# Means of squares in four column quarters, last output weights packed four to a slot, and moved steps in a two-block transformer kernel

## The chip, the cores and the metric

One core of one Trainium2 chip runs the whole program in one launch. The metric is the device time of the kernel in microseconds (us), the median of several executions. Engines are named as the profile names them: PE is TensorE (matmul), DVE is VectorE, ACT is ScalarE, POOL is GpSimd, SP issues the weight DMAs.

## What is computed

Sequence 512, width 1024, batch 1. Two layers of a first block, then one layer of a second block. Cut to what matters here:

```python
for l in range(2):                       # first block
    h = rms_norm(x, g_pre_mix[l]); z = h @ w_in[l]        # k, v, q, conv parts, two gates
    q, k = partial_rope(q), partial_rope(k)               # first 16 of 64 columns are rotated
    mix = (sigmoid(ga) * (band_attention(q, k, v) @ w_attn) + sigmoid(gb) * (conv @ w_conv)) @ w_out[l]
    x = x + rms_norm(mix, g_post_mix[l])
    h = rms_norm(x, g_pre_ffn[l])
    x = x + rms_norm((silu(h @ w_gate) * (h @ w_up)) @ w_down, g_post_ffn[l])
# second block
h = rmsnorm(x, g) * (1 + sc_a) + sh_a;  proj = h @ w_in_2
o = concat(diff(proj), forgetting(proj), stick_breaking(proj), sparse(proj))   # 4 mixers, 4 heads each
x = x + gt_a * (o @ w_out_2)             # width 1024 in, 1024 out
h = rmsnorm(x, g) * (1 + sc_m) + sh_m
x = x + gt_m * conv_ffn(h)
# stick_breaking: a = exp(log_sigmoid(z) + reversed exclusive cumsum of log_sigmoid(-z)), causal
```

Each `rms_norm` needs the mean of x*x over the width, that is over the partitions, since x lies transposed: eight pieces `m.xT[:, k, :]` of 128 x 512, k the eighth of the width.

## The kernel before

**Products.** Every weight tile is 1024 x 128 fp32, eight slices k of 128 x 128. The kernel splits both operands into a rounded high part and a low part (fp32r) and adds hi*hi, hi*lo and lo*hi. `chunk` in `tensor_program` does one tile: a *group* is one k, three matmuls (L493 to L495) of 128 x 512; a chunk is eight groups. ACT rounds the weight tile (`split_hi`, L901, WR to WH), DVE subtracts (`split_lo`, L1395, into WL). Tile n goes through one of 3 WH slots, so `split_hi(n)` waits until tile n-3 is done; both are issued two tiles ahead. SP fetches tiles into a ring of 5 slots; a slot is free when the tile five places earlier is done.

**Orders.** Each engine runs its own program in the order in which it is written; semaphores join them. `later` puts a step in a list, and the chunks take it off at k = 2, 4 and 6. In the second block a list, `SECOND_ORDER`, says after how many groups each step of the attention units comes; all engines walk the same list.

**Handoffs.** Between stages x changes, and the next product needs new input. After the first block's `out` and `down` products, DVE per k does `out_normed` (L1636), the addition to x (L1639) and, one k behind, the low part HL of the new input (`write_xl`, L1421); ACT does the high part HH (`write_xh`, L936) and the square (L925). PE runs three chunks interleaved (`three_chunks`) as the pieces come. Between them stand the means of x: one fp32 matmul per k with a 128 x 128 matrix of 1/1024 (L510), all 8 accumulated in bank `misc`. Its reciprocal root RX is wanted for the first eviction of the first chunk (DVE), and that frees the bank that the fourth chunk writes. These means stand in four handoffs (v = 0 to 3). In the second block, `mean_of_x` for v = 4 comes before the products, and `write_h` (DVE L1725, ACT L1112, DVE L1722) makes the input after RB.

**q chunks.** After k and v, eight chunks q. When chunk q j is done, DVE evicts it (`rope_raw`, L1437); `exchange` on ACT's queue issues 4 small DMAs (L951) that swap the rotated rows; DVE adds them two chunks later (`rope_turned`, L1447, L1449). On ACT, chunk q j holds `split_hi` of q j+2 at k = 0 and the exchange of q j-1 at k = 2. On DVE it holds `split_lo` of q j+2, `rope_turned` of q j-2, and `rope_raw` of q j. Chunk q j+2 writes the PSUM bank of q j. Then the convolution stage starts, whose second pair of score matmuls (L572) waits for DVE's first minimum (L1562).

**Stick heads.** Units 0 and 1 of the second block: per row block q, ACT copies the scores, then abs, exp, ln (L1226 to L1235); DVE makes the weights' logarithm (`stick_weights`, L1965 to L1979) and ACT its exponential (L1240). That exponential stood at the step `norm` of ACT's list. Four small matmuls with copies (`bias_vector`, PE L715, ACT L1122) share bank `misc`.

**Last output product.** `mixed` o (o = 0 to 7) multiplies the first six slices, into x; when the sparse mixer's two outputs are there, `mixedb` o adds the last two. Before, each mixedb o is a weight tile with its own slot, 128 KB load, split and chunk of two groups, in two alternating banks. Then POOL adds the squares (L2145), and PE takes the mean (L624, L626).

Of the kernel before, what the change touches and what calls it, by code (L numbers as in the profile page):

```python
# [11 lines left out]
P = 128  # L12
# [79 lines left out]
TILE.update({("mixedb", o): TILE["mixed", o] for o in range(KT)})  # L92
PART = {"mixed": (0, 6), "mixedb": (6, KT)}
# [17 lines left out]
THIRD = [("v", _l, 0) for _l in range(LAYERS)] + [("gate", _l, 1) for _l in range(LAYERS)] + [("v2", 4), ("gate2", 1)]  # L111
_turn, BANK = 0, {}
# [88 lines left out]
def second_order():  # L201


    beside = {24 + 6 * j + 4: [("vector", j)] for j in range(4)}
# [42 lines left out]
    values(5, [2, 2, 3, 1, 3, 1, 3, 3, len(PROJ) * KT - at[0] - 18])  # L247
# [142 lines left out]


# [61 lines left out]
def tensor_program(e, m, c):  # L453
# [49 lines left out]

    def mean_of_x(v, k):
# [189 lines left out]
    def projections():  # L694
# [38 lines left out]
    NSA_BANK = 1 - BANK["phi", 0]  # L733
# [102 lines left out]
    three_chunks(*(chunk(name, m.HH, m.HL, ready=h_ready("mix2")) for name in PROJ[:3]))  # L836
# [30 lines left out]
    three_chunks(*(chunk(name, m.HH, m.HL, ready=h_ready("ffn2")) for name in (("gate2", 0), ("val2", 0), ("gate2", 1))))  # L867
# [13 lines left out]
def scalar_program(e, m, c):  # L881
# [1561 lines left out]
```

## Time and profile before

| | before |
|---|---|
| median of 3 runs | 2564.13 us (2563.07 to 2564.67) |
| the profiled execution | 2563.87 us |
| its span, first to last instruction | 2562.1 us |
| PE busy | 2465.8 us (96%), so 96.3 us idle |
| DVE, ACT, POOL busy | 1386.4, 924.4, 165.6 us |
| mean granted TensorE clock | 0.985 of full speed |

The span is the profiled execution's time less 1.77 us that lie outside it. A row's start is in us from the first instruction; for a wait, the number in brackets is the idle time of that engine just ahead of the row, and what ended it.

### The profile page before, as it was taken

How to read it: one execution, taken by the hardware profiler on the slowest of the kernel's cores; microseconds unless marked ns; L12 is line 12 of the kernel's file. 1: busy time of each engine (PE TensorE's matmuls, PEld its weight loads, DVE VectorE, ACT ScalarE, POOL GpSimd, SP SyncE). 2: the span in 40 equal slices, each digit the busy share in tenths (PEclk: the TensorE clock that was granted, in tenths of full speed). 3: DMA queues.
4: the chain of work that ended last, by engine and by line, in shares of the span. 5: the costliest groups of instructions: out<-in, count | busy, mean ns of one | idle time of the engine just before them, and what ended most of it. 6: DMA issues, size and time to landing. Idle time of an engine off the chain costs nothing. (4 is left out here: it accounts for less than half of the span.)

```text
span 2562.1 us, 29119 instructions
## 1 busy us (share of the span) xinstructions
PE 2465.8 (96%) x11017; PEld 1892.7 (74%) x11017; DVE 1386.4 (54%) x2471; ACT 924.4 (36%) x1583; POOL 165.6 (6%) x131
## 2 busy tenths in 40 slices
PE   8999999999999999999999999999889988899999
PEld 6766788868888777667887788887555655688887
DVE  5666555465554467665554555445655564655532
ACT  3344322242222233543223332322555553433321
POOL 0010000101110000000001111100000000000000
PEclk9999999999999999999999999999899999899999
DMA  4222233323333422122333233343211121233332
GB/s 154 80 60 65 75 123 122 109 83 119 120 115 125 138 74 78 59 66 91 117 117 104 91 113 117 115 140 115 65 56 59 64 64 31 85 98 93 97 119 87
DMA packets 69642, 243.46 MB, mean 95 GB/s; under 512 B 8278, under 2 KB 9558, under 8 KB 69504
## 3 DMA queue, kind: packets, MB, share of 16 engines
q1 hardware_dynamic: 66240, 234.44, 29.7%
q10 hardware_dynamic: 2432, 3.41, 0.4%
q0 software_dynamic: 832, 3.75, 0.4%
q8 instruction: 89, 1.46, 0.2%
q14 instruction: 49, 0.40, 0.1%
HBM read 238.12 MB, written 2.13 MB: 94 GB/s over the span
## 5 line engine op out<-in xcount | busy, mean ns | idle before, releaser
L493 PE MATMUL bank<-HH,WH 128*128 128x512 f32 x2088 | 863.0, 413 | 32.2 <-DVE HL L1421 24.5
L495 PE MATMUL bank<-HH,WL 128*128 128x512 f32 x2088 | 820.9, 393 | 0.0
L494 PE MATMUL bank<-HL,WH 128*128 128x512 f32 x2088 | 820.1, 393 | 0.0
L1395 DVE TENSOR_TENSOR WL<-WR,WH 128x1024 fp32r<-128x1024 f32 (+2 forms) x401 | 493.1, 1230 | 372.2 <-ACT WH L901 372.1
L901 ACT ACTIVATE WH<-WR 128x1024 fp32r<-128x1024 f32 (+2 forms) x401 | 415.6, 1037 | 635.3 <-PE bank L495 532.2
L493 PEld LDWEIGHTS bank<-HH,WH 128*128 128x128 f32 x2088 | 396.3, 190 | 171.4 <-issue 95.7
L494 PEld LDWEIGHTS bank<-HL,WH 128*128 128x128 f32 x2088 | 396.5, 190 | 85.2 <-issue 12.0
L495 PEld LDWEIGHTS bank<-HH,WL 128*128 128x128 f32 x2088 | 395.3, 189 | 85.1
L493 PE MATMUL bank<-FH,WH 128*128 128x512 f32 x528 | 206.6, 391 | 0.0
L495 PE MATMUL bank<-FH,WL 128*128 128x512 f32 x528 | 205.7, 390 | 0.0
L494 PE MATMUL bank<-FL,WH 128*128 128x512 f32 x528 | 205.5, 389 | 0.0
L1505 DVE SCALAR_TENSOR_TENSOR MP<-WR,CS,MP 128x128 f32<-128x128 f32 x336 | 118.3, 352 | 11.9
L495 PEld LDWEIGHTS bank<-FH,WL 128*128 128x128 f32 x528 | 99.1, 188 | 20.4
L494 PEld LDWEIGHTS bank<-FL,WH 128*128 128x128 f32 x528 | 99.2, 188 | 20.3
L493 PEld LDWEIGHTS bank<-FH,WH 128*128 128x128 f32 x528 | 99.2, 188 | 20.3
L2163 POOL TENSOR_TENSOR CV<-CV,RX 128x512 f32<-128x512 f32 x44 | 73.2, 1665 | 446.0 <-ACT CV L1061 446.0
L1065 ACT ACTIVATE FH<-CV 128x512 fp32r<-128x512 f32 x44 | 27.8, 632 | 181.3 <-DVE CV L1663 181.3
L1663 DVE TENSOR_TENSOR CV<-CV,bank 128x512 f32<-128x512 f32 x44 | 30.2, 687 | 115.9 <-PE bank L495 115.7
L2145 POOL TENSOR_TENSOR QS<-QS,SCR 128x512 f32<-128x512 f32 x35 | 46.7, 1333 | 647.1 <-ACT SCR L1042 623.3
L990 ACT ACTIVATE SCR<-SCR,ST 128x256 f32<-128x256 f32 (+1 forms) x64 | 36.0, 563 | 128.7 <-DVE ST L1562 128.7
L2155 POOL TENSOR_TENSOR CV<-CV,RX 128x512 f32<-128x512 f32 x16 | 33.3, 2083 | 537.3 <-DVE CV L1532 537.3
L1562 DVE CUSTOM_DVE_ANT_0 SCR<-bank,AUX,NSINK 128x256 f32<-128x256 f32 (+1 forms) x64 | 35.0, 547 | 54.4 <-PE bank L572 54.4
(289 smaller groups left out, 2713.0 us busy)
## 6 DMA issues: line engine op xcount, KB each, us to landing
WR<-in_weights SPq DMA_DIRECT2D x433, 512.0 KB, 3.6
WR<-in_weights SPq DMA_DIRECT2D x8, 384.0 KB, 3.1
xT<-in_x SPq DMA_DIRECT2D x8, 256.0 KB, 6.9
out_x<-xT ACTq DMA_DIRECT2D x8, 256.0 KB, 3.9
WINN<-bias_vectors POOLq DMA_DIRECT2D x1, 1824.0 KB, 7.0
ROPE<-ROPE ACTq DMA_DIRECT2D x80, 16.0 KB
STRIP<-bias_vectors POOLq DMA_DIRECT2D x1, 1024.0 KB, 7.0
WR<-in_weights SPq DMA_DIRECT2D x8, 128.0 KB, 2.2
```

The lines of the kernel that those rows point to most:

```text
L493: e.matmul(bank, hi, hi_x[:, k0 + k, :], start=first and k == ks[0], stop=False)
L494: e.matmul(bank, hi, lo_x[:, k0 + k, :], start=False, stop=False)
L495: mm = e.matmul(bank, lo, hi_x[:, k0 + k, :], start=False, stop=last and k == ks[-1])
L901: e.activation(m.WH[:, n % SPLIT, k0:k1, :], m.WR[:, place % RING, k0:k1, :], ACT.Copy).then_inc(*c.up("split_hi", ("hi", n)))
L990: e.activation(dst, dst, ACT.Exp, bias=col(0, a, q), scale=-1.0, accum_out=col(1, a, q)).then_inc(*c.up("exponent", ("p", hp, q, a)))
L1395: e.tensor_tensor(m.WL[:, r, k0:k1, :], m.WR[:, r, k0:k1, :], m.WH[:, s, k0:k1, :].bitcast(F32), ALU.subtract).then_inc(*c.up("split_lo", ...
L1505: e.scalar_tensor_tensor(m.MP[:, :], w[:, k, :], m.CS[:, k:k + 1], m.MP[:, :], ALU.mult, ALU.add).then_inc(*c.up("ada", ("ada_part", idx, ...
L1562: e.tensor_tensor_reduce(dst, m.sb[a][:, 0:w], m.AUX[:, b0:b0 + w], 1.0, m.NSINK[:, sink:sink + 1], ALU.add, ALU.min, col(0, a, q)).then_i ...
L1663: e.tensor_tensor(sil, sil, bank_of("up", l, j), ALU.mult).then_inc(*c.up("f_in", ("f_in", l, j), ("acc_free", "up", l, j)))
L2145: e.tensor_tensor(m.SQA, m.SQA, m.tmp[o % 2], ALU.add).then_inc(*c.up("sq_add", ("sq_out_added", r, o), *([("sq_sum", r)] if o == KT - 2 e ...
L2155: e.tensor_tensor(m.CV[:, 0:S], m.CV[:, 0:S], m.RX, ALU.mult).then_inc(*c.up("conv_normed", ("conv", l, pair)))
L2163: e.tensor_tensor(sil, sil, m.RX, ALU.mult).then_inc(*c.up("silu_normed", ("silu", l, j)))
```

## The change

- **Means of x by quarters (v = 0 to 3).** Four squares are kept in four buffers, and four matmuls with a 128 x 32 matrix put the mean of each into its own 32 rows of `misc`; the second four squares are added to these. ACT copies the bank (`keep_parts`), and one 128 x 128 matmul (`mean_of_parts`) sums the four quarters; the factor 32 is in the activation's scale. It comes three groups ahead of the end of the three chunks.
- **HH first.** In the interleaved chunks of all six handoffs PE does hi*HH and lo*HH when HH is there, and waits for HL only for the third matmul.
- **DVE in `add_out`:** the low part of the piece before comes ahead of the addition to x. **In `qkv`:** the eviction of k 1 comes ahead of that of v 0.
- **q chunks:** ACT's `split_hi` moves from k = 0 to k = 3, behind the exchange.
- **Stick heads:** ACT's exponential is a step of its own, `weight`, one or two steps later; the four bias vectors come every 3 groups from the third, instead of every 6 from the fourth; a few steps of units 1 and 5 move by one group.
- **mixed:** tile 1 and the phi tiles use bank 1 and the others bank 0 (before all in bank 0); mixed 0 takes its slices in the order 2, 3, 4, 5, 0, 1.
- **mixedb:** four tiles' last two slices share one slot, filled by 4 DMAs of 128 KB, so 2 splits of full width in place of 8 of a quarter; three banks in turn. Its mean goes by quarters too, with no sums on POOL. The splits of tile `gate2` 1 move into `write_h`.

```diff
-    BANK[_name] = 2 if _name in THIRD else 0 if _name in BESIDE else _turn
+    BANK[_name] = 2 if _name in THIRD else int(_name in SPARSE_OTHER) if _name in BESIDE else _turn
...
+            if ready_hi is not None:
+                ready_hi(k)
+                e.matmul(bank, hi, hi_x[:, k0 + k, :], start=first and k == ks[0], stop=False)
+                e.matmul(bank, lo, hi_x[:, k0 + k, :], start=False, stop=False)
+                ready(k)
+                mm = e.matmul(bank, hi, lo_x[:, k0 + k, :], start=False, stop=last and k == ks[-1])
...
+    def mean_part(v, part):
+        if part == 0:
+            take_misc("xp", v)
...
+        e.wait_ge(*c.at("sq_x", v, 4 * part + 3))
+        for i in range(4):
+            mm = e.matmul(m.misc[32 * i:32 * i + 32, :], m.const("mean", 32), m.sqx[i], start=part == 0, stop=part == 1,
+                          skip_group_check=True)
+        mm.then_inc(*c.up("mean_done", ("xm_part", v, part)))
+
+    def mean_of_parts(v):
+        take_misc("xm", v)
+        e.matmul(m.misc[:, :], m.const("mean", P), m.sqx[0], start=True, stop=True).then_inc(*c.up("mean_done", ("xm", v)))
...
         for k in range(KT):
             next(one)
-            if v is not None:
-                mean_of_x(v, k)
             if k >= 1:
                 next(two)
             if k >= 3:
                 next(three)
+            if v is not None and k in (3, 6):
+                mean_part(v, k // 6)
         next(two)
+        if v is not None:
+            mean_of_parts(v)
         whole(three)
...
         for j in range(KT):
-            whole(chunk(("q", l, j)))
+            whole(chunk(("q", l, j), split_at=3))
             later(lambda j=j: exchange("q", l, j))
...
     for o in range(KT):
-        whole(chunk(("mixedb", o), m.O2BH, m.O2BL, k0=-6, ks=[6, 7], ready=mixed_ready if o == 0 else None))
-    mean_of_out(4)
+        mixed_rest(o)
+        if o == 5:
+            mean_of_mixed(0)
+    mean_of_mixed(1)
+    take_misc("om", 4)
+    e.wait_ge(*c.at("sq_x", 5, KT - 1))
+    e.matmul(m.misc[:, :], m.const("mean", P), m.sqx[3], start=True, stop=False)
+    e.wait_ge(*c.at("parts", 5))
+    e.matmul(m.misc[:, :], m.const("mean", P), m.sqx[0], start=False, stop=True).then_inc(*c.up("mean_done", ("om", 4)))
```

ACT's queue in the q chunks of a layer, before: L951 are the DMAs of `exchange`, L901 is `split_hi`. The first DMAs are those of k 0 and k 1.

```order
L951 DMA ROPE_108<-ROPE_106 8x512 x8
L901 ACTIVATE WH<-WR 128x1024 x3
L951 DMA ROPE_108<-ROPE_106 8x512 x4
L901 ACTIVATE WH<-WR 128x1024
L951 DMA ROPE_108<-ROPE_106 8x512 x4
L901 ACTIVATE WH<-WR 128x1024
```

The same place after the change; L1030 are the DMAs, L972 the splits.

```order
L1030 DMA ROPE_108<-ROPE_106 8x512 x8
L972 ACTIVATE WH<-WR 128x1024 x2
L1030 DMA ROPE_108<-ROPE_106 8x512 x4
L972 ACTIVATE WH<-WR 128x1024
L1030 DMA ROPE_108<-ROPE_106 8x512 x4
```

The three splits in a row were those of q 1, q 2 and q 3; that of q 3, and each after it, now stands behind the 4 DMAs of the exchange of its chunk.

DVE's queue at a handoff (`add_out`), before: L1636 is `out_normed`, L1639 the addition to x, L1421 the low part.

```order
L1636 SCALAR_TENSOR_TENSOR SCR<-OUT,SM,QS 128x512
L1639 TENSOR_TENSOR xT<-xT,SCR 128x512
L1636 SCALAR_TENSOR_TENSOR SCR<-OUT,SM,QS 128x512
L1639 TENSOR_TENSOR xT<-xT,SCR 128x512
L1421 SCALAR_TENSOR_TENSOR HL<-xT,SM,HH 128x512
L1636 SCALAR_TENSOR_TENSOR SCR<-OUT,SM,QS 128x512
```

The same place after the change; L1723, L1728 and L1508 are the same three.

```order
L1723 SCALAR_TENSOR_TENSOR SCR<-OUT,SM,QS 128x512
L1728 TENSOR_TENSOR xT<-xT,SCR 128x512
L1723 SCALAR_TENSOR_TENSOR SCR<-OUT,SM,QS 128x512
L1508 SCALAR_TENSOR_TENSOR HL<-xT,SM,HH 128x512
L1728 TENSOR_TENSOR xT<-xT,SCR 128x512
L1723 SCALAR_TENSOR_TENSOR SCR<-OUT,SM,QS 128x512
```

The low part of a piece moved ahead of the next piece's addition to x.

PE's queue at the end of the last output product, after the change: L913 to L915 are `mixed_rest`, L924 is `mean_of_mixed(1)`, L935 and L937 the two last means, L502 the first product of the next stage.

```order
L913 MATMUL bank<-O2BH,WH 128x512
L914 MATMUL bank<-O2BL,WH 128x512
L915 MATMUL bank<-O2BH,WL 128x512
L924 MATMUL bank<-SCR,CO 32x512 x3
L935 MATMUL bank<-QS,CO 128x512
L937 MATMUL bank<-SCR,CO 128x512
L502 MATMUL bank<-HH,WH 128x512
```

Two whole means stand there as before, with three quarters ahead of them; before, the first read POOL's sum of squares.

## Rows read from the trace of the kernel before

**Rows 1.** The page's busy line: engine, busy us, share, instructions.
```profile
PE 2465.8 (96%) x11017; PEld 1892.7 (74%) x11017; DVE 1386.4 (54%) x2471; ACT 924.4 (36%) x1583; POOL 165.6 (6%) x131
```
**Rows 2.** PE's waits: engine line, releaser, us in total, times, longest.
```profile
PE bank L493 <- DVE HL L1421: 24.5, 4, 9.2
```
**Rows 3.** Timeline of PE, layer 0's second handoff: start, us, instruction, idle before.
```profile
519.73 0.77 PE L493 MATMUL bank<-HH,WH 128*128 128x512 f32 x1 [5.09 <-DVE HL L1421]
...
528.14 1.02 PE L510 MATMUL bank<-SCR,CO 128*128 128x512 f32 x2
...
529.23 0.40 PE L494 MATMUL bank<-HL,WH 128*128 128x512 f32 x1
...
544.55 0.39 PE L495 MATMUL bank<-HH,WL 128*128 128x512 f32 x1
```
**Rows 4.** Timeline of PE: two heads into two column halves, one fp32 pair.
```profile
1861.47 1.08 PE L787 MATMUL bank<-TURN,V 128*64 128x512 f32 x4
```
**Rows 5.** Timeline of ACT and DVE, the same handoff.
```profile
517.57 0.72 ACT L936 ACTIVATE HH<-xT,SM 128x512 fp32r<-128x512 f32 x1 [1.54 <-DVE xT L1639]
...
521.56 0.74 DVE L1636 SCALAR_TENSOR_TENSOR SCR<-OUT,SM,QS 128x512 f32<-128x512 f32 x1
...
523.61 0.74 DVE L1636 SCALAR_TENSOR_TENSOR SCR<-OUT,SM,QS 128x512 f32<-128x512 f32 x1
...
531.27 0.72 ACT L936 ACTIVATE HH<-xT,SM 128x512 fp32r<-128x512 f32 x1 [0.80 <-DVE xT L1639]
...
541.04 0.67 ACT L930 ACTIVATE RX<-bank,EPSB 128x512 f32<-128x512 f32 x1
...
542.41 0.69 DVE L1657 TENSOR_TENSOR CV<-bank,RX 128x512 f32<-128x512 f32 x1
```
**Rows 6.** Timeline of ACT and DVE, layer 1's q chunks.
```profile
929.17 2.01 ACT L901 ACTIVATE WH<-WR 128x1024 fp32r<-128x1024 f32 x2 [6.16 <-issue]
...
943.09 0.69 DVE L1437 SCALAR_TENSOR_TENSOR ROPE<-bank,RX 128x512 f32<-128x512 f32 x1 [2.89 <-PE bank L495]
...
943.81 2.62 ACTq L951 DMA_DIRECT2D ROPE<-ROPE  x4
...
944.42 1.22 DVE L1395 TENSOR_TENSOR WL<-WR,WH 128x1024 fp32r<-128x1024 f32 x1
...
945.55 0.68 DVE L1447 TENSOR_TENSOR ROPE<-ROPE,AUX 128x512 f32<-128x512 f32 x1
```
**Rows 7.** Timeline: eviction of q 7, second scores of layer 1.
```profile
975.73 0.69 DVE L1437 SCALAR_TENSOR_TENSOR ROPE<-bank,RX 128x512 f32<-128x512 f32 x1 [1.56 <-PE bank L495]
...
978.12 0.92 PE L572 MATMUL bank<-KT,ZQ 64*128 64x384 f32 x4 [0.21 <-DVE ST L1562]
```
**Rows 8.** Timeline around the stick heads.
```profile
1847.85 0.68 DVE L1798 COPY Z<-bank 128x512 f32<-128x512 f32 x1
...
1849.34 1.03 PE L715 MATMUL bank<-CV,ST 33*9 33x260 f32 x2 [6.37 <-ACT BVS L1122]
...
1855.67 1.04 PE L764 MATMUL bank<-CO,SCR 128*128 128x128 f32 x8
...
1891.91 1.09 PE L684 MATMUL bank<-CO,V2RAW 128*128 128x128 f32 x4 [5.51 <-ACT V2RAW L1143]
```
**Rows 9.** Timeline from the first mixedb to the end of the next three chunks.
```profile
2165.01 0.47 PE L493 MATMUL bank<-O2BH,WH 128*128 128x512 f32 x1 [0.89 <-issue]
...
2188.56 1.83 PE L624 MATMUL bank<-QS,CO 128*128 128x512 f32 x2 [4.25 <-POOL QS L2145]
2189.43 0.74 DVE L2081 SCALAR_TENSOR_TENSOR xT<-bank,MOD,xT 128x512 f32<-128x512 f32 x1
...
2194.42 1.41 DVE L1725 SCALAR_TENSOR_TENSOR SCR<-xT,GS,QS 128x512 f32<-128x512 f32 x2 [1.34 <-ACT QS L932]
...
2215.69 0.39 PE L495 MATMUL bank<-HH,WL 128*128 128x512 f32 x1
```
**Rows 10.** Busy time by stretch: us, each engine's busy (instructions), granted clock.
```profile
2184.00:2203.00 19.00, 10.36 (x22) 5.51 (x21) 13.91 (x18) 9.24 (x14) 1.89 (x2) 0.64 0.11 33
```

More of the change, by code:

```diff
@@ L67, in load_order @@
         if name == ("phi", 0):
-            out += PROJ + BESIDE + [("mixedb", o) for o in range(KT)]
+            out += PROJ + BESIDE + [("mixedb", h) for h in range(2)]
         if name[0] in ("ada", "phi", "mixed") or name in PROJ:
@@ L91 @@
 BESIDE = ([("mixed", o) for o in range(3)] + [("phi", j) for j in range(4)] + [("mixed", o) for o in range(3, KT)])
-TILE.update({("mixedb", o): TILE["mixed", o] for o in range(KT)})
-PART = {"mixed": (0, 6), "mixedb": (6, KT)}
+MIXED_BANK = [2, 0, 1, 2, 0, 1, 2, 0]
+PART = {"mixed": (0, 6)}
 Q_TILE = {"diff": 0, "fox": 4, "stick": 8, "slc": 12, "win": 12}
@@ L201, in second_order @@
 def second_order():
-    beside = {24 + 6 * j + 4: [("vector", j)] for j in range(4)}
+    beside = {24 + 3 * j + 3: [("vector", j)] for j in range(4)}
     beside.update({50: [("forget",)], 53: [("gates",)], 62: [("factor", 0)], 64: [("factor", 1)]})
@@ L861, in tensor_program, with mixed_rest, mean_of_mixed @@
     whole(gemm)
-    for o in range(KT):
-        whole(chunk(("mixedb", o), m.O2BH, m.O2BL, k0=-6, ks=[6, 7], ready=mixed_ready if o == 0 else None))
-    mean_of_out(4)
-    three_chunks(*(chunk(name, m.HH, m.HL, ready=h_ready("ffn2")) for name in (("gate2", 0), ("val2", 0), ("gate2", 1))))
+    def mixed_rest(o):
+        name, b = ("mixedb", o // 4), MIXED_BANK[o]
+        n, bank = N[name], m.acc[b][:, :]
+        s, r = n % SPLIT, PLACE[name] % RING
+        e.wait_ge(*c.at("lo", n))
+        e.wait_ge(*c.at("acc_free", *state["acc"][b]))
+        state["acc"][b] = "mixedb", o
+        for j in range(2):
+            if o == 0:
+                mixed_ready(6 + j)
+            hi, lo = m.WH[:, s, 2 * (o % 4) + j, :], m.WL[:, r, 2 * (o % 4) + j, :]
+            e.matmul(bank, hi, m.O2BH[:, j, :], start=j == 0, stop=False)
+            e.matmul(bank, hi, m.O2BL[:, j, :], start=False, stop=False)
+            mm = e.matmul(bank, lo, m.O2BH[:, j, :], start=False, stop=j == 1)
+        mm.then_inc(*c.up("chunk_done", ("rest_done", o), *([("done", n)] if o % 4 == 3 else [])))
+    def mean_of_mixed(part):
+        if part == 0:
+            e.wait_ge(*c.at("o_free", *state["o"]))
+        e.wait_ge(*c.at("sq_x", 5, 3 if part == 0 else 6))
+        for i in range(4 - part):
+            mm = e.matmul(m.ob[32 * i:32 * i + 32, :], m.const("mean", 32), m.sqx[i], start=part == 0, stop=part == 1,
+                          skip_group_check=True)
+        mm.then_inc(*c.up("mean_done", ("xm_part", 5, part)))
+    for o in range(KT):
+        mixed_rest(o)
[7 more added lines that the diff above has]
+    e.matmul(m.misc[:, :], m.const("mean", P), m.sqx[0], start=False, stop=True).then_inc(*c.up("mean_done", ("om", 4)))
+    three_chunks(*(chunk(name, m.HH, m.HL, **h_ready("ffn2")) for name in (("gate2", 0), ("val2", 0), ("gate2", 1))))
     whole(chunk(("val2", 1), m.HH, m.HL))
@@ L1112, in write_h @@
             e.activation(m.HH[:, k, :], m.tmp[k % 4], ACT.Identity, bias=shift(k)).then_inc(*c.up("h_hi", ("h_hi", stage, k)))
+            if k == 2 and stage == "ffn2":
+                split_hi(N["gate2", 1])
     rstd(m.RB, ("xm", 4)).then_inc(*c.up("norm", ("rb", "mix2")))
@@ L1308, in scalar_program @@
             scores(*which)
-        elif what == "norm" and UNITS[which[0]][0] == "stick":
+        elif what == "weight":
             stick_normed(*which)
@@ L1329, in square_mixed @@
         e.wait_ge(*c.at("x", 5, o))
-        if o >= 2:
-            e.wait_ge(*c.at("sq_out_added", 4, o - 2))
-        e.activation(m.tmp[o % 2], m.xT[:, o, :], ACT.Square).then_inc(*c.up("square", ("sq_out", 4, o)))
+        if o >= 4:
+            e.wait_ge(*c.at("xm_part", 5, 0))
+        e.activation(m.sqx[o % 4], m.xT[:, o, :], ACT.Square).then_inc(*c.up("square", ("sq_x", 5, o)))
     for o in range(KT):
-        whole(chunk(("mixedb", o), lambda o=o: square_mixed(o), nk=2))
-    split_hi(N["gate2", 1])
+        if o in (0, 4):
+            split_hi(N["mixedb", o // 4] + AHEAD)
+        square_mixed(o)
+    e.wait_ge(*c.at("xm_part", 5, 1))
+    e.activation(m.sqx[0], m.ob[:, :], ACT.Copy, scale=32.0).then_inc(*c.up("square", ("parts", 5)))
     rstd(m.RB, ("om", 4)).then_inc(*c.up("norm", ("rb", "ffn2")))
@@ L1728, in write_h @@
                 lo(k - 1)
+            if k == 4 and stage == "ffn2":
+                split_lo(N["gate2", 1])
         lo(KT - 1)
@@ L2203, in load @@
                 e.wait_ge(*c.at("done", N[before]))
+        if name[0] == "mixedb":
+            for i in range(4):
+                e.dma_start(m.WR[:, r, 2 * i:2 * i + 2, :], m.d["weights"][TILE["mixed", 4 * name[1] + i]][:, 6:KT, :]).then_inc(
+                    *c.up(f"landed{r}", *([("landed", place)] if i == 3 else []), by=16))
+            return
         k0, k1 = PART.get(name[0], (0, KT))
```

93 lines of the change are left out of this document (54 added, 39 removed).

## The prediction

> **What bounds the kernel.** I read the page's busy line first: PE is busy 96% of the span, DVE 54%, ACT 36% [rows 1]. So only three things count: PE's work, PE's 96.3 us of waits, and waits that the change adds. The wait table gives the largest kind: PE at the first product of a handoff, for DVE's low part, 24.5 us in four places, the longest (9.2) at the start of the program [rows 2]. The timelines of the handoffs, the q chunks, the stick heads and the tail follow, because the diff touches these. Last I asked for the granted clock where waits are long: 0.64 on average from 2184 to 2203 [rows 10], so part of it at 1.2 GHz instead of 2.4. A long wait costs its length and something behind it.
>
> **Durations.** A q chunk is 24 matmuls in 5.44 us (eviction of q 1 at 943.09 and of q 7 at 975.73, six chunks, [rows 6, 7]): 0.227 each, 0.68 a group. A full fp32 matmul of 128 x 512 holds PE 0.86 (528.14 to 529.23, less 0.23 for a matmul of the chunk that falls in between; [rows 3]).
>
> **Handoffs v = 0 to 3.** Before, in layer 0's second handoff: PE starts at 519.73 and the three chunks end at 544.78 (544.55 + 0.23) [rows 3], 25.05 us. Of these 24 x 0.68 = 16.3 are products and 8 x 0.86 = 6.9 the means; 1.8 is the low clock behind the wait. PE is slower than DVE here: DVE gives a piece every 2.05 us (521.56 to 523.61) [rows 5].
> After: HH 0 is there at 517.57 + 0.72 = 518.29 [rows 5], and PE starts then, 1.44 earlier. PE's work is 16.3 + two parts + 0.9. A part is four fp32 matmuls into four quarters of the rows. No row shows quarters. Two fp32 matmuls into two halves of a bank are 4 instructions in 1.01 us (1861.47 to the next row's 1862.48; the row itself says 1.08) [rows 4], where one behind the other would take 1.72. So halves do run side by side. For a part I take 1.0; the bounds are 0.9 (one matmul) and 4 x 0.86 = 3.4.
> Now pieces bound the second half. HH 7 started at 531.27 [rows 5]. In the new order of DVE each low part waits for ACT's HH of its piece, which makes a piece about 0.08 slower (2.13), and the first addition waits for one more low part (0.7). So x 7 is there near 532.5, its HH (0.72) and square (0.61) are done near 534.0. There PE takes the second part: 534.1 + 1.0 + 7 groups left (4.8) + final mean 0.9 = 540.8.
> The final mean then stands only 3 groups ahead of the end of the chunks, and the first eviction needs RX: Ln 0.67, Exp 0.63, eviction 0.69, with hops some 2.2 (541.04 to 543.10) [rows 5]. Three groups are 2.04. The next chunk waits 0.2 to 0.3 for the bank: cover is just gone. With 0.4 for the low clock that stays behind the shorter wait, a handoff gains about 3.3, four gain **13.2** (10 to 16).
> The Trainium skill, "TensorE: Matmul & The Clock Gate", Part 3, "Measured speedup vs the span model", has three column tiles of 32 at 2.38 times the speed of one behind the other. By it three of 0.86 take 1.08, and a part of four (estimate) 1.2; ten parts then give back 2 us of the gain. The row of halves says less than that, and the sum goes by the row.
>
> **HH first, second block's input.** PE starts one low part earlier there: **0.7** (0 to 1.4).
>
> **q chunks.** The one move that costs. Before, in steady state, `rope_raw` of q 1 is issued at 943.09, ACT issues its 4 DMAs from 943.81 for 2.62, while `split_hi` had gone ahead at the chunk's start, so `split_lo` at 944.42 waits for nothing [rows 6]. The issues do hold ACT: at 929.17 it sat 6.16 "issue" behind such DMAs [rows 6]. After, ACT splits behind the exchange; DVE's queue is unchanged: `split_lo`, `rope_turned`, `rope_raw`. This closes a loop without PE: `rope_raw` 0.72, four issues 2.62, a gap 0.09, `split_hi` 1.04, 0.03, `split_lo` 1.13, `rope_turned` 0.72 + 0.61 (its row at 945.55 stands 1.13 behind `split_lo`'s), next `rope_raw`. With the durations of [rows 6] that is 6.97 a chunk against PE's 5.44: 1.53 too long. PE doesn't see it at first, since chunk q j+2 needs only the bank of q j. From 943.28 for q 1, `rope_raw` comes at 950.3, 957.2, 964.2, 971.2, 978.2, 985.2 for q 2 to q 7; before, that of q 7 was at 975.73 [rows 7]. PE stalls 0.2 ahead of q 6 and 1.5 ahead of q 7, and the rest at the convolution stage: its second score matmuls (978.12, waiting for DVE, [rows 7]) stand 2.39 behind the last `rope_raw`, so at 987.5. A loss of 9.4 per layer. PE waits some 7 us in one piece there and comes back at the low clock: about 1.5 more (in rows 3, a wait of 5.09 was followed by 1.8). Two layers: **-21.9**. Lower bound 0, if the issues overlap the split; upper -25.
>
> **Stick heads.** PE waits 6.37 for ACT's bias vector at 1849.34, behind an exponential of the same list, and the next turn starts at 1855.67 [rows 8]. The exponential moved, so this goes; but bias vectors stand earlier in the list, so vector 0 waits 1.4 or so, and the next chunk's bank waits for the eviction at 1847.85, which stands on DVE behind `stick_weights` [rows 8]: 3 to 4 us return. First turn near 1851: **+3.5** (2 to 5). The wait of 5.51 at 1891.91 [rows 8] shrinks about 2, then DVE's chain bounds: **+1.5** (0 to 3).
>
> **mixed in two banks, order of slices.** It removes short bank waits (about 5 us in all), but most returns while PE waits for the last turned rows from ACT: **+1.5** (0 to 5).
>
> **The tail.** Before: first mixedb at 2165.01, eviction of the last at 2189.43, first piece of the new input (h_in) at 2194.42, chunks end at 2215.92 (2215.69 + 0.23) [rows 9]. In between stand eight chunks of six matmuls (1.37) each, waits for POOL's sums and for splits (4.25 in the row at 2188.56), and two means. After: start 2164.0 (the wait of 0.89 goes); 8 x 1.37 + a part 1.0 = last product 2175.9. POOL is out; squares go straight to PE. Eviction to h_in took 4.99 with a mean at the low clock; with two means at the full one some 4.9: h_in 2180.9. The three chunks took 21.5 from h_in; with PE at the high clock and HH first I take 19.5 (19.2 to 20.9; the split of `gate2` 1 inside `write_h` holds the third chunk). End 2200.4 to 2201: **+15** (13 to 16.5).
>
> **Sum.** Gains 13.2 + 0.7 + 3.5 + 1.5 + 1.5 + 15 = 35.4; loss 21.9; net 13.5. Against the profiled execution's 2563.87 (span 2562.10 + 1.77; 0.26 below the median): 2550.4, on the median's basis 2550.6, say 2550.5.
>
> **Rivals.**
> *B, the exchange loop costs nothing.* If ACT's split runs while the DMAs are issued, or the turn of the swapped rows has slack that I miss, the 21.9 falls away: 2528.5. Against it: the 6.16 "issue" behind the DMAs, and every link of the loop has a row. It decides by one number, the distance of two `rope_raw`. 0.15.
> *C, everything mechanical holds but the gains come half.* The stick waits only move (another list entry is late), and the handoffs are held by RX or pieces: 2.5 a handoff, 13 in the tail, 0.7 for the second block's input, nothing from stick and mixed: 10 + 13 + 0.7 - 22, about 2 faster: 2562 (2557 to 2567). 0.12.
> *D, slower: quarter tiles don't run side by side.* Then a part is 3.4 to 3.6 instead of 1.0. Four handoffs have two parts each, the tail one and a rest of three quarters: ten by 2.5 are 25 lost, 2563.9 - 13.5 + 25 = 2575.5. It decides from a part of about 2.4 us on (ten by 1.35 eat the net gain). Against it the halves in 1.01 [rows 4]; for it, that no row shows a quarter. The Trainium skill's table named above would put this out of question. 0.08.
> Rest 0.05: clock or order effects that I don't see.
>
> **How the numbers follow.** My forecast (A, 0.60) is 2550.5 with a range of its own of 2542 to 2557, from the bounds of terms: handoffs ±3, tail ±2, stick and mixed ±4, q +4, not all at once. The whole range reaches to B's 2528 and into C: 2527 to 2561. About 0.2% (5 us) is what a measurement of this kernel tells from no change: faster is below 2559. A and B are faster, C in part: 0.84; same 0.07; slower, D and some of C and the rest, 0.09.
>
> **What the changed profile would show.**
> Handoffs: PE's first product waits only for ACT's HH and starts about 1.4 earlier in the same chain; a part of four quarters lasts 1.0; the chunks take 22.5 from there instead of 25; the first eviction behind them waits for RX under 0.5.
> q chunks: ACT's split behind 4 issues, `rope_raw` 6.97 apart from q 2 on, DVE idle for WH, a PE wait of some 7 us at the convolution's second scores. If these are 5.44 apart, B holds.
> Stick: no 6.37; a new wait of PE for the eviction of Z. Tail: no POOL sums, last product 11.9 after the first, h_in 5 later, and the granted clock from first mixedb to the end near 1 but for one dip.
> The prediction is wrong in kind if a part lasts over 2.4, or if the loop is not closed; wrong in size if the low clock behind the new 7 us waits costs more than 1.5, or if the stick heads return what they gain.

## The result, and the profile after

| | before | after |
|---|---|---|
| median, 18 runs each | 2564.16 us (2561.3 to 2567.0) | 2562.73 us (2553.4 to 2566.4) |
| ratio | | 0.9985, 95% interval 0.9978 to 0.9992 |
| the profiled execution, its span | 2563.87, 2562.1 us | 2566.37, 2564.3 us |
| PE busy | 2465.8 us | 2476.5 us |
| mean granted clock | 0.985 | 0.975 |

The change gains 0.15%, where 0.5% was forecast, and the time lies outside the range. The times after stand in two heaps: eight of 18 from 2553.4 to 2557.7, ten from 2562.5 to 2566.4. The profiled execution is of the upper heap. Differences of single stages are read from traces, one execution each, and executions of one kernel differ: by 3 us in the first 130 us, by 2.7 at the stick heads, by 11 from phi on to the first mixedb (all between the profiled execution and e1 or e15 below).

The busy line after. PE is busier by 10.7 us, although the quarters took work away.

```profile
PE 2476.5 (97%) x11039; PEld 1899.5 (74%) x11039; DVE 1381.9 (54%) x2465; ACT 927.1 (36%) x1582; POOL 157.2 (6%) x123
```

Handoff of layer 0, PE's timeline: start, us, instruction, idle before. L502, L503 and L505 are the three matmuls with HH first, L528 a quarter, L535 the final mean, L510 the next chunk.

```profile
529.75 0.76 PE L502 MATMUL bank<-HH,WH 128*128 128x512 f32 x1 [3.80 <-ACT HH L1015]
...
531.80 0.80 PE L502 MATMUL bank<-HH,WH 128*128 128x512 f32 x1 [0.44 <-ACT HH L1015]
...
546.03 0.63 PE L528 MATMUL bank<-SCR,CO 128*32 128x512 f32 x3
546.05 0.62 PE L528 MATMUL bank<-QS,CO 128*32 128x512 f32 x1
546.48 0.60 PE L528 MATMUL bank<-SCR,CO 128*32 128x512 f32 x3
546.50 0.59 PE L528 MATMUL bank<-QS,CO 128*32 128x512 f32 x1
547.02 0.50 PE L502 MATMUL bank<-HH,WH 128*128 128x512 f32 x1
...
549.89 1.02 PE L535 MATMUL bank<-SCR,CO 128*128 128x512 f32 x2
...
553.18 0.47 PE L510 MATMUL bank<-HH,WH 128*128 128x512 f32 x1 [0.21 <-DVE CV L1744]
```

PE's wait fell from 5.09 [rows 3] to 3.80. Four quarters run side by side: a part takes 0.99 (546.03 to 547.02). The chunks take 23.2 from the first product to 552.97, and RX makes the next one wait 0.21 (0.39 in handoff v2).

Granted clock there (stretch, us, busy of PE, PEld, DVE, ACT, POOL, clock, DMA share, GB/s), before and then after:

```profile
519.00:525.00 6.00, 5.27 (x13) 3.29 (x14) 5.90 (x10) 3.69 (x6) 0.00 (x0) 0.72 0.01 3
525.00:545.00 20.00, 20.00 (x78) 14.48 (x77) 9.49 (x15) 9.95 (x14) 0.60 (x1) 1.00 0.14 38
```
```profile
529.00:537.00 8.00, 6.81 (x18) 4.73 (x19) 7.49 (x12) 4.86 (x8) 0.00 (x0) 0.58 0.01 2
537.00:553.00 16.00, 15.96 (x74) 10.67 (x73) 9.13 (x13) 8.64 (x13) 0.00 (x0) 1.00 0.18 61
```

PE starts earlier but works at 1.2 GHz for longer: 0.42 of 8 us are lost, 3.4 us, against 0.28 of 6, 1.7 us.

The q chunks of layer 0, DVE, ACT and PE:

```profile
76.39 0.68 DVE L1524 SCALAR_TENSOR_TENSOR ROPE<-bank,RX 128x512 f32<-128x512 f32 x1
77.11 2.62 ACTq L1030 DMA_DIRECT2D ROPE<-ROPE  x4
79.83 1.06 ACT L972 ACTIVATE WH<-WR 128x1024 fp32r<-128x1024 f32 x1 [5.94 <-issue]
80.92 1.23 DVE L1482 TENSOR_TENSOR WL<-WR,WH 128x1024 fp32r<-128x1024 f32 x1 [3.12 <-ACT WH L972]
83.39 0.68 DVE L1524 SCALAR_TENSOR_TENSOR ROPE<-bank,RX 128x512 f32<-128x512 f32 x1
...
84.22 0.47 PE L510 MATMUL bank<-HH,WH 128*128 128x512 f32 x1 [1.28 <-DVE ROPE L1524]
...
99.76 1.65 PE L609 MATMUL bank<-KT,ZQ 64*128 64x384 f32 x4 [6.92 <-DVE ST L1649]
```

`rope_raw`, the eviction of a q chunk, stands 7.00 apart. The wait at the second scores is 6.92, and again 6.92 in layer 1, at 993.81.

The place that was not forecast is the stage of the phi tiles. PE's timeline before (L764, L490) and after (L802, L507):

```profile
2093.58 1.09 PE L764 MATMUL bank<-CO,SCR 128*128 128x128 f32 x8 [1.47 <-DVE SCR L1939]
2094.72 0.30 PE L490 MATMUL bank<-KPHL,WH 128*128 128x128 f32 x1
```
```profile
2098.30 1.35 PE L802 MATMUL bank<-CO,SCR 128*128 128x128 f32 x8 [2.04 <-DVE SCR L2028]
...
2121.21 0.47 PE L507 MATMUL bank<-KPHL,WH 128*128 128x128 f32 x1
```

And busy time by stretch there, before and after:

```profile
2098.00:2104.00 6.00, 6.00 (x48) 4.42 (x46) 3.15 (x13) 4.33 (x14) 0.00 (x0) 1.00 0.33 77
```
```profile
2090.00:2098.00 8.00, 5.95 (x26) 3.58 (x26) 6.87 (x22) 3.78 (x9) 0.00 (x0) 1.00 0.20 74
2099.00:2129.00 30.00, 30.00 (x123) 22.22 (x122) 12.42 (x39) 12.87 (x31) 0.00 (x0) 0.50 0.17 52
```

The wait ahead of phi grew from 1.47 to 2.04 us, and 0.7 us behind its end TensorE went to 1.2 GHz for 31 us (all of the 30 us of the last row, and parts of a us at either side). PE is busy all the time there, so the same instructions took twice as long.

The tail after, as in [rows 9]:

```profile
2180.08 0.39 PE L913 MATMUL bank<-O2BH,WH 128*128 128x512 f32 x1
...
2192.39 0.75 DVE L2171 SCALAR_TENSOR_TENSOR xT<-bank,MOD,xT 128x512 f32<-128x512 f32 x1 [0.61 <-PE bank L915]
...
2193.95 1.10 PE L935 MATMUL bank<-QS,CO 128*128 128x512 f32 x2 [0.40 <-ACT QS L1416]
...
2197.32 1.42 DVE L1812 SCALAR_TENSOR_TENSOR SCR<-xT,GS,QS 128x512 f32<-128x512 f32 x2 [4.18 <-ACT QS L1011]
...
2217.91 0.39 PE L505 MATMUL bank<-HL,WH 128*128 128x512 f32 x1
```

The same instruction was looked up in both traces at the borders of the stages. Its start after less its start before is the shift; the term is the difference of two shifts. The last two columns have the terms of two more executions of the changed kernel, e1 (2563.1) and e15 (2551.2) of the experiments:

| stage | shift at its end | term measured | forecast | e1 | e15 |
|---|---|---|---|---|---|
| handoff v0 and V of layer 0 | +0.25 | +0.25 | -3.3 | -1.3 | -2.6 |
| q chunks, layer 0 | +10.95 | +10.70 | +10.95 | +10.7 | +10.7 |
| handoff v1 | +8.41 | -2.54 | -3.3 | -3.1 | -2.8 |
| handoff v2 | +5.88 | -2.53 | -3.3 | -1.7 | -2.6 |
| q chunks, layer 1 | +16.43 | +10.55 | +10.95 | +10.6 | +10.6 |
| handoff v3 | +12.88 | -3.55 | -3.3 | -4.3 | -3.6 |
| second block's input | +12.20 | -0.68 | -0.7 | -0.7 | -0.7 |
| stick heads | +10.80 | -1.40 | -5.0 | -4.1 | -1.5 |
| mixed, up to the wait ahead of phi | +4.72 | -6.08 | -1.5 | -4.6 | -6.1 |
| **phi to the first mixedb** | +15.07 | **+10.35** | **0** | **+10.6** | **-1.0** |
| tail and rest | +2.2 | -12.9 | -15 | -12.7 | -14.0 |
| sum | | +2.2 | -13.5 | -0.8 | -13.5 |

The border behind the q chunks lies where the clock was still low: in the profiled execution the shift settled only at +11.31 and +16.89, so the last 0.4 of each q term stands in the handoff behind it.

At the stick heads the profiled execution is not the usual case. The instruction at their end, before, after and in e1, and the granted clock over 16 us there, after and in e1:

```profile
1935.02 0.50 PE L493 MATMUL bank<-HH,WH 128*128 128x512 f32 x1
1945.82 0.50 PE L510 MATMUL bank<-HH,WH 128*128 128x512 f32 x1
1941.07 0.50 PE L510 MATMUL bank<-HH,WH 128*128 128x512 f32 x1
```
```profile
1900.00:1916.00 16.00, 13.01 (x54) 10.24 (x56) 10.03 (x12) 6.64 (x10) 0.00 (x0) 0.79 0.11 34
1900.00:1916.00 16.00, 13.53 (x71) 9.94 (x70) 7.95 (x13) 6.03 (x13) 0.00 (x0) 0.95 0.11 34
```

Of the 15 traces that have the new order of the stick heads, twelve gain 3.6 to 4.3 there, and three (the profiled one, e15, e16) 1.4 to 1.5.

### The profile page after: what moved, and what is told of

It reads as the page before. It is cut to its first block, busy times and chain, and to the rows that moved or that the text cites. A ratio compares the mean times of both kernels' runs of the same rounds, so it can differ in the third digit from the quotient of the medians.

```text
span 2564.3 us, 29128 instructions
## 1 busy us (share of the span) xinstructions
PE 2476.5 (97%) x11039; PEld 1899.5 (74%) x11039; DVE 1381.9 (54%) x2465; ACT 927.1 (36%) x1582; POOL 157.2 (6%) x123
## 4 chain that ended last, share of the span: by engine, by line
PE 88%; DVE 4%; ACT 3%; ACTq 2%; issue 2%; DMA 0%; SPq 0%; DVEq 0%
PE bank L510 25%; PE bank L512 24%; PE bank L511 24%; PE bank L609 2%; ACTq L1030 2%; PE bank L632 2%; PE bank L502 1%; PE bank L621 1%; PE bank L505 1%; PE bank L503 1%; PE bank L787 1%; PE bank L825 1%; ACT WH L972 1%; PE bank L802 1%; DVE WL L1482 1%
## 5 line engine op out<-in xcount | busy, mean ns | idle before, releaser
L510 PE MATMUL bank<-HH,WH 128*128 128x512 f32 x1944 | 790.7, 407 | 8.9 <-DVE ROPE L1524 5.5
L512 PE MATMUL bank<-HH,WL 128*128 128x512 f32 x1944 | 763.6, 393 | 0.0
L511 PE MATMUL bank<-HL,WH 128*128 128x512 f32 x1944 | 762.8, 392 | 0.0
L1482 DVE TENSOR_TENSOR WL<-WR,WH 128x1024 fp32r<-128x1024 f32 (+1 forms) x395 | 487.9, 1235 | 379.9 <-ACT WH L972 379.7
L972 ACT ACTIVATE WH<-WR 128x1024 fp32r<-128x1024 f32 (+1 forms) x395 | 414.5, 1050 | 626.3 <-PE bank L512 427.6
L510 PEld LDWEIGHTS bank<-HH,WH 128*128 128x128 f32 x1944 | 367.7, 189 | 132.4 <-issue 63.4
L512 PEld LDWEIGHTS bank<-HH,WL 128*128 128x128 f32 x1944 | 367.7, 189 | 78.8
L511 PEld LDWEIGHTS bank<-HL,WH 128*128 128x128 f32 x1944 | 368.4, 190 | 71.8 <-issue 3.1
L510 PE MATMUL bank<-FH,WH 128*128 128x512 f32 x528 | 206.6, 391 | 0.0
L1592 DVE SCALAR_TENSOR_TENSOR MP<-WR,CS,MP 128x128 f32<-128x128 f32 x336 | 118.3, 352 | 11.9
L512 PEld LDWEIGHTS bank<-FH,WL 128*128 128x128 f32 x528 | 99.1, 188 | 20.8
L510 PEld LDWEIGHTS bank<-FH,WH 128*128 128x128 f32 x528 | 99.2, 188 | 20.3
L2251 POOL TENSOR_TENSOR CV<-CV,RX 128x512 f32<-128x512 f32 x44 | 74.4, 1691 | 438.2 <-ACT CV L1143 438.2
L502 PE MATMUL bank<-HH,WH 128*128 128x512 f32 x144 | 66.7, 463 | 28.3 <-ACT HH L1015 12.7
L2233 POOL TENSOR_TENSOR QS<-QS,SCR 128x512 f32<-128x512 f32 x28 | 37.7, 1347 | 623.3 <-ACT SCR L1122 623.3
L609 PE MATMUL bank<-KT,ZQ 64*128 64x256 f32 (+1 forms) x256 | 54.7, 505 | 13.8 <-DVE ST L1649 13.8
```

Of the source, the lines that this page charges most:

```text
L502: e.matmul(bank, hi, hi_x[:, k0 + k, :], start=first and k == ks[0], stop=False)
L510: e.matmul(bank, hi, hi_x[:, k0 + k, :], start=first and k == ks[0], stop=False)
L511: e.matmul(bank, hi, lo_x[:, k0 + k, :], start=False, stop=False)
L512: mm = e.matmul(bank, lo, hi_x[:, k0 + k, :], start=False, stop=last and k == ks[-1])
L609: e.matmul(m.sb[a][:, 0:w], m.ZQ[half[a], pair, P * q:P * q + P], m.KK[half[a], t, k0:k0 + w], start=True, stop=True).then_inc(*c.up("scor ...
L972: e.activation(m.WH[:, n % SPLIT, k0:k1, :], m.WR[:, place % RING, k0:k1, :], ACT.Copy).then_inc(*c.up("split_hi", ("hi", n)))
```

## The experiments

"q back" is the changed kernel with one edit undone:

```diff
-            whole(chunk(("q", l, j), split_at=3))
+            whole(chunk(("q", l, j)))
```

How long TensorE was at 1.2 GHz behind the wait is worked out from rows like those above (a stretch of 8 us at a mean of 0.58 is 6.7 us at half speed and the rest at full).

| run | kernel | median (all executions) | wait ahead of phi in the trace, and the clock behind it |
|---|---|---|---|
| e1 | changed | 2563.5 (2550.9 to 2566.6, 12) | 2.01, low for 31 |
| e2 | q back | 2533.4 (2529.4 to 2542.9, 6) | 2.05, low for 31 |
| e3 | before + split_at=3 | 2583.0 (2582.0 to 2584.4, 5) | |
| e4 | q back, mixed edits undone | 2534.8 (2534.0 to 2536.5, 4) | 1.47, stays |
| e5 | changed + filled wait | 2547.4 (2545.6 to 2549.1, 5) | 0.20, stays |
| e6 | q back + filled wait | 2530.3 (2528.8 to 2531.5, 4) | filled, stays |
| e7 | q back, slices undone | 2535.2 (2531.5 to 2537.1, 4) | 1.88, stays |
| e8 | q back, banks undone | 2535.1 (2534.6 to 2535.9, 4) | 1.47, stays |
| e9 | e8, two memsets more | 2540.7 (2536.4 to 2541.0, 4) | 2.50, low for 7 |
| e10 | e6, HH first undone | 2530.8 (2529.0 to 2533.3, 4) | |
| e11 | e6, whole means | 2545.6 (2543.9 to 2546.8, 4) | |
| e12 | e6, stick order undone | 2530.9 (2530.3 to 2532.0, 4) | |
| e13 | e8, one memset more | 2535.0 (2533.7 to 2543.2, 5) | 1.95, low for 7 |
| e14 to e16 | changed, one execution each | 2557.4, 2551.2, 2566.7 | 2.05, 2.04, 2.04; low for 10, 3, 31 |

**e1, the changed kernel again.** 

> The changed kernel itself, run again. In its profiled execution the stage with the phi tiles, from about 2098 to 2128, ran at 1.2 GHz, 10 to 12 us longer than at the other level. Theory: this stage falls to the low level in some executions and not in others, and that makes the two heaps of times (2553 to 2558, and 2562 to 2566). Then the times again fall into two heaps about 10 us apart, and a profile from the lower heap would show the stage at full clock. Rival: the stage always runs at the low level and the heaps come from elsewhere; then a profile from the lower heap shows it low too.

The two heaps were there again: 2551.0 to 2555.1 in four of 12, 2563 to 2567 in seven, one at 2559.1. The trace was again of the upper heap.

**e2, the q edit alone undone.** 

> The changed kernel with ACT's split in the q chunks back at k = 0. Theory (closed loop over the exchange, 10.7 us per layer): evictions of q chunks again 5.44 apart, no 6.9 us wait at the second scores, 21 us less than the changed kernel: about 2541, or 2532 where the phi stage keeps the full clock. Rival (the exchange loop is not what costs there): less than 5 us of difference.

The times are 2529.4 to 2535.0 in four executions and 2542.6 and 2542.9 in two. Each heap is about 22 us below that of the changed kernel. The wait at the second scores is 0.21 again, as before, and `rope_raw` stands 5.44 apart. The loop is shown, and its price.

**e3, the q edit alone done.** 

> The kernel before with only the split of the q chunks moved to k = 3. Theory: 21 to 22 us slower than before, about 2585.5, with evictions 6.97 to 7.0 apart. Rival (loss only together with the other edits): within 3 us of before.

It is slower by 19.5 us (ratio 1.0078, 1.0065 to 1.0091), 2 short of the expectation. The trace has the same loop in the old kernel, 7.0 us from split to split:

```profile
78.99 1.06 ACT L901 ACTIVATE WH<-WR 128x1024 fp32r<-128x1024 f32 x1 [5.93 <-issue]
...
85.99 1.06 ACT L901 ACTIVATE WH<-WR 128x1024 fp32r<-128x1024 f32 x1 [5.93 <-issue]
...
98.92 1.65 PE L572 MATMUL bank<-KT,ZQ 64*128 64x384 f32 x4 [6.91 <-DVE ST L1562]
```

The rival, a loss only together with the other edits, falls.

**e4, the mixed edits undone too.** 

> As e2, and the edit on mixed undone too: all mixed and phi tiles in bank 0, slices of mixed 0 in order 0 to 5. Theory one: this edit gained the 5 to 6 us between 2058 and 2098, so 5 to 6 slower than e2 where the clock is alike. Theory two: this edit is also what makes the phi stage fall to the low clock, since it changes the waits ahead of it; then phi keeps the full clock here and the kernel is 4 to 6 faster than e2's low executions.

Both halves came true. At the wait ahead of phi its trace is 5.2 behind that of e2; from there on it gains 13.8: the wait is 1.47 and phi keeps its clock. Part of the 13.8 is not phi's, since a stretch at the low clock near 2125 was 3.4 us long here and 10.2 in e2. The spread is 2.5 us in place of 13.5.

**e5 and e6, the wait filled.** Eight matmuls behind mixed 2:

```diff
+                if name == ("mixed", 2):
+                    e.wait_ge(*c.at("acc_free", "mixed", 1))
+                    for _ in range(8):
+                        e.matmul(m.acc[1][:, :], m.O2H[:, 0, 0:P], m.O2H[:, 0, :], start=True, stop=True)
```

> The changed kernel with eight more matmuls of 128 x 512 (their result is overwritten, none of the computation is left out) that PE does after mixed 2, in its wait of 2.04 us ahead of the phi tiles. Eight take 1.8 us, so they fit into the wait. Theory (the fall of the clock hangs on that wait, since the granted clock drops about 1 us behind its end): the phi stage keeps 2.4 GHz, one heap of times, 2551 to 2556. Rival (the light products of the phi stage bring it down by themselves): the profile shows phi at 0.5 again and the times stay in two heaps, median about 2563.

> Both repairs: ACT's split of the q chunks back at k = 0, and the eight filling matmuls. Theory: 2529 to 2532 in every execution, lower than all kernels so far. Rival as in the run before: two heaps, 2530 and 2542.

The trace of e5, PE around the wait, and the clock behind it:

```profile
2093.67 1.98 PE L518 MATMUL bank<-O2H 128*128 128x512 f32 x8
2095.84 1.09 PE L806 MATMUL bank<-CO,SCR 128*128 128x128 f32 x8 [0.20 <-DVE SCR L2032]
```
```profile
2100.00:2116.00 16.00, 14.71 (x110) 11.26 (x107) 11.03 (x38) 10.22 (x28) 0.00 (x0) 1.00 0.32 101
```

Work that nobody needs makes the changed kernel 16 us faster (2563.5 to 2547.4), and its two heaps one. The two medians come from different batches, in which the kernel before took 2563.5 and 2561.8; by the ratios to it, 0.9989 and 0.9944, the gain is 11.5 us. The rival, that the light phi products bring the clock down by themselves, falls: they are the same here. e6 beats both kernels: ratio to before 0.9877 (0.9864 to 0.9891).

**e7 and e8, which half of the mixed edit.** 

> As e2 (split back) with mixed 0 taking its slices in the order 0 to 5 again, banks as changed. Theory: the order of the slices removed the waits of 1.00 to 1.17 near 2065 on O2L, and the banks that of 2.76. Then this is about 1 slower than e2 outside phi, and phi falls to the low clock as in e2 if the banks are its cause; it keeps the full clock if the slices are.

> As e2 with all mixed and phi tiles in bank 0 again, slices as changed. Theory: the wait of 2.75 ahead of mixed 2 is back (3 to 4 us slower), the wait ahead of phi is 1.47 and not 2.04, and phi keeps the full clock: 2533 to 2535 in every execution. Rival (the slices are the cause): two heaps 10 us apart.

With the old banks the wait is 1.47, the clock stays, and the wait ahead of mixed 2 is back (3.29): 2535.1, all within 1.4 us. With the old slices the wait is 1.88 and the clock stayed in the one trace, that of the fastest execution; the spread of 5.6 us leaves open whether it always does. So most of the longer wait is the banks'.

**e9 and e13, the wait made longer with the old banks.** In e9 one of the cleared buffers is in use, so part of the output is changed; no step waits on the value.

```diff
+        if (u, q) == (7, 3):
+            e.memset(m.SQA, 0.0)
+            e.memset(m.tmp[4], 0.0)      # e9 only
```

> The kernel of e8 (phi at the full clock in every execution, 2534.6 to 2535.9, wait ahead of it 1.47 us) with two memsets of unused buffers on DVE ahead of the last normalisation that this wait is for. They make the wait 0.6 to 1.2 longer, so 2.1 to 2.7 us, at the same place of the program and with the same banks. Theory (the length of the wait decides): the phi stage falls to the low clock in some or most executions, 2545 to 2548 there. Rival (the fall hangs on the banks, or on something else of the changed kernel): 2535.7 to 2536.5 in every execution, the wait alone.

> As e9 with one of the two memsets, of a buffer that is unused at that time (nothing of the computation is left out or changed). The wait ahead of phi should be 1.95 to 2.0 us, about what it is in the changed kernel (2.04), with the old banks. Theory (the length of the wait decides on the fall, whatever the banks): some executions fall to the low clock there, others not; two or more heaps above 2535.6. Rival: all executions within 1 us of 2535.6.

With the wait of 1.95 the clock fell at its end, with that of 2.50 about 0.5 us before its end. So the old banks do not protect phi; the length of the wait is what the falls go with. In e13 three executions stand at 2533.7 to 2535.0 and two at 2539.3 (the traced one) and 2543.2; that the other four differ by the same fall is not shown. In e9 the clock was back after 7 us, so the loss there was 3 us behind the wait, not the 10 that I expected. By the ratios to before, 0.9904 and 0.9894 against 0.9896 for e8, neither median tells a loss from noise; the traces show the falls:

```profile
2080.50:2085.80 5.30, 5.15 (x26) 5.09 (x28) 2.38 (x4) 3.12 (x5) 0.00 (x0) 0.50 0.04 15
2087.00:2095.00 8.00, 8.00 (x60) 5.60 (x60) 4.21 (x15) 4.51 (x14) 0.00 (x0) 1.00 0.31 96
```

**e14 to e16, what a lower execution looks like.** 

> The changed kernel once more, for the trace of an execution from the lower heap (2551 to 2557). Theory one: in that heap the phi stage does not fall at all. Theory two: it falls as always and comes back early, as in e9, where it was back after about 5 us; then an execution near 2553 shows some 5 us at the low level and not 28.

> The same as e14, another execution: no fall in the phi stage in the lower heap by theory one, an early return from it by theory two.

> The same as e14, a third execution: no fall in the phi stage in the lower heap by theory one, an early return from it by theory two.

Theory two holds. e15 (2551.2), clock behind the same wait of 2.04:

```profile
2096.00:2098.00 2.00, 2.00 (x11) 2.00 (x11) 0.02 (x1) 1.85 (x3) 0.00 (x0) 0.50 0.00 0
2098.00:2100.00 2.00, 2.00 (x13) 1.49 (x11) 1.23 (x1) 1.04 (x3) 0.00 (x0) 0.73 0.00 0
2100.00:2102.00 2.00, 2.00 (x17) 1.53 (x16) 0.51 (x4) 0.66 (x3) 0.00 (x0) 1.00 0.04 8
```

In e16 (2566.7) it stayed at 0.50 until past 2128. The fall came in all five traces of the changed kernel, 3, 10 and three times 31 us long. Of the 15.5 us between e15 and e16, 11.3 arise between that wait and the first mixedb, so how long the fall lasts makes the heap.

**e10, HH first undone.** 

> As e6 (both repairs), but PE waits for the low part ahead of the first of the three matmuls again in all six handoffs. Theory: each handoff starts 1.4 later and gives back some of it where pieces are waited for anyway: 5 to 8 slower than e6. Rival (the first wait only moves, as the low clock behind it lasts as long): under 2.

Only 0.5 slower in the median, which these executions don't tell from nothing. But the rival's reason does not hold at the handoffs. PE's wait was 4.59 in place of 3.80 in the handoff of layer 0, and the low stretch was 6.8 us long in both traces there, as in v2 and v3 (in e10 it began 2.2 us ahead of that first product). The first product of the second block's input comes 3.56 us later in e10 than in e6: 0.78 is the longer wait there, and 2.8 were lost in v1 to v3 (0.6, 1.3 and 0.9). The trace gets 3.2 of it back near 2115, where e6 has 10 us at the low clock and e10 3. First products in e6 and e10, then the stretch in each:

```profile
1790.29 0.76 PE L502 MATMUL bank<-HH,WH 128*128 128x512 f32 x1 [3.08 <-ACT HH L1198]
1793.85 0.47 PE L510 MATMUL bank<-HH,WH 128*128 128x512 f32 x1 [3.86 <-DVE HL L1813]
```
```profile
2113.00:2125.00 12.00, 11.12 (x38) 7.08 (x38) 6.25 (x19) 4.16 (x8) 0.00 (x0) 0.57 0.14 44
2113.00:2125.00 12.00, 9.82 (x55) 6.82 (x56) 8.89 (x31) 5.78 (x13) 0.00 (x0) 0.86 0.15 46
```

The mean clock of e10's four executions was 0.987 to 0.989 against 0.985 or 0.986 in e6. Whether HH first brings the lower clock later, or chance does, stays open.

**e11, whole means in the place of quarters.** The matmul writes all of `misc` with the 128-column matrix. 

> As e6, but each part of a mean in the four handoffs v = 0 to 3 is done by four full 128 x 128 matmuls, one behind the other, in place of four quarters (the scale is adapted, so the same mean is computed). Theory: a part takes 3.4 to 3.5 in place of 0.98, so 2.5 more for each of eight parts: 20 slower than e6, 2550. Rival (parts lie in waits for the pieces, so their length costs little): under 10.

15.3 slower by the medians, 12.8 by the ratios to before. The timeline has a part from 531.98 to 535.01, 3.0 us. Up to the start of the stick heads the shift is 21 to 22 us, as expected; 4 come back near 2120, where e6 has a stretch at the low clock of 10 us and e11 one of 3. One row of each:

```profile
2118.00:2122.00 4.00, 4.00 (x11) 1.77 (x10) 1.05 (x3) 2.37 (x4) 0.00 (x0) 0.50 0.24 73
```
```profile
2138.00:2142.00 4.00, 4.00 (x22) 2.53 (x20) 2.47 (x4) 2.33 (x5) 0.00 (x0) 1.00 0.40 122
```

**e12, the stick order undone.** 

> As e6 with the steps of the stick heads, of the bias vectors and of units 0, 1 and 5 in the order of the kernel before. Theory (from the shift between the traces): the order is worth 1 to 2 us, since the wait for the bias vector of 6.4 comes back but the waits for the eviction of Z and for the turned rows go. Forecast of the prediction: 5 slower than e6.

0.6 slower, which so few executions don't tell from nothing. Here too the trace says more than the median: at the start of the second block's products e12 was 1.2 behind e6, at the end of the stick heads 5.1 (the rows below, e6 and e12), at the end of the program 1.3. So the order is worth 4.0 in its own stage; most of it came back near 2115, where e12 too has 3 us at the low clock and e6 10.

```profile
1920.12 0.50 PE L510 MATMUL bank<-HH,WH 128*128 128x512 f32 x1
1925.26 0.50 PE L508 MATMUL bank<-HH,WH 128*128 128x512 f32 x1
```

## Why the prediction was wrong

**The step that failed** is the one on mixed: "It removes short bank waits ... but most returns while PE waits for the last turned rows". I priced the wait that takes their place by its length alone. It grew by 0.57 us (1.47 to 2.04), and with that the stage behind it fell to 1.2 GHz: +10.35 in the profiled execution, +10.6 in e1, -1.0 in e15, where the fall was short. The text had no term for a clock that falls behind a wait of 2 us; it counted the low clock only behind the long waits, and left such effects to a rest of 0.05. With the wait filled (e5), the ratio to before is 0.9944, that is 2549.8 on the basis of the forecast of 2550.5. That this comes so near is in part luck, since other terms were off both ways: v0 and the tail gave less than forecast, mixed more. Rival C's number, 2562, was nearly hit, and that is luck too: its 13 for the tail was right, but it gave nothing to mixed and the stick heads, which gained 7.5 together, and had nothing for the 10 of the phi tiles.

**Right in mechanism and size.** The loop in the q chunks: 7.00 for 6.97, a wait of 6.92 for "some 7", 21.25 for 21.9 (22 with the rest of the low clock behind the borders); undone alone 22, done alone 19.5. A part of four quarters: 0.99 for 1.0, so rival D was out. The Trainium skill's table on column tiles ("TensorE: Matmul & The Clock Gate", Part 3, "Measured speedup vs the span model") gave an estimate of 1.2; the trace has 0.99, and it decides. RX waits 0.21 to 0.39 for 0.2 to 0.3. The input of the second block: 0.68 for 0.7. In the tail, last product 12.1 behind the first for 11.9, and h_in 4.93 behind the last eviction for 4.9.

**Right in mechanism, off in size.** Handoffs v1 to v3 gained 2.9 on average for 3.3. The prediction left 0.4 for the low clock behind the shorter wait; 3.4 of PE's time were lost there, and the chunks took 23.2 for 22.5. Behind the six waits of 5.09 with the old order (before and e3) the clock was low for 3.4 us three times and for 6.8 three times; behind the waits of 3.80 it was 6.8 in all 45, three in each of 15 traces. Of the gain, HH first has 2.8 in the trace of e10, and the quarters 13 to 15 against whole means in the same places (e11); DVE's new order was not run alone. In v0 nothing was gained in the profiled trace: PE waited for the weights' low parts at 8.47, and a wait of 2.08 (before 1.64) at the turn of V, at 42.94, was followed by a fall, which in e1, with a wait of 2.06, it was not; there 1.3 was gained. The stretch behind it, of the changed kernel as profiled and of e1:

```profile
45.00:50.00 5.00, 5.00 (x18) 3.98 (x17) 2.84 (x5) 0.00 (x0) 0.00 (x0) 0.74 0.00 0
```
```profile
45.00:50.00 5.00, 5.00 (x23) 4.13 (x23) 3.60 (x6) 0.00 (x0) 0.00 (x0) 1.00 0.21 61
```

The mixed edit itself removed 4.6 (e1) to 6.1 for 1.5, up to the wait that it lengthened. The tail gave 12.9 for 15, just below its lower bound of 13: the three chunks took 20.8 from h_in for 19.5.

**The stick heads** gave 3.6 to 4.3 for 5.0 in twelve traces, 4.0 in e12 against e6, but 1.4 in the profiled execution, where the low clock near 1843 lasted 3.4 us longer than in e1, and another 3.4 us of it came near 1913. The 6.37 went, a new wait of 2.95 for the eviction of Z came (forecast 3 to 4), and PE's wait for the turned rows of unit 1 grew from 1.81 to 2.44 behind the wait for V2RAW (5.51 to 3.51).

**What stays open** is what ends a fall: behind the same wait and the same instructions the clock was low for 3, 10 and 31 us. No run here steers it.

## What to carry to other kernels

When an edit moves or lengthens a wait of PE from 1.5 to 2 us, ask what runs behind it: here the wait cost 0.6 us more, and the clock behind it 10 in the profiled execution. Fill such a wait with matmuls into a free bank, and look at all executions, not at the median: two heaps are a sign. Read a stage from more than one trace before it is called a miss. And before a step is moved behind another in one queue, go round the loop that the two queues form and compare its length to the bound engine's time for a round.

## What the runs showed of the hardware

At the place ahead of phi, PE's waits of 1.47 us (before, e3, e4, e8) were not followed by a fall of the granted clock, nor was that of 1.88 (e7); with those of 1.95, of 2.01 to 2.05 and of 2.50 the clock fell in each of eight traces, between 0.5 us before the end of the wait and 1.2 behind it. Filled with eight matmuls, the place showed no fall in five traces. At the turn of V in layer 0, a wait of 2.05 to 2.10 was followed by one in eight of 16 traces, one of 1.64 or 1.65 in neither of two (before, e3). How long the clock stays low differs between executions of one kernel at several places (3, 10 or 31 us behind phi's wait), and the difference can hide a gain of 3 to 4 us of a stage in the median of four executions (e10, e12). Four fp32 matmuls of 128 x 32 into four quarters of the rows cost 0.99 us, a full one 0.86.
